# A place for tile 3's squares on ScalarE, and dense picks that rank 136 sums for 256

### What does this kernel compute?

```python
h = h + jnp.concatenate([o_mla, o_gdn], axis=-1) @ w_out[i]
n2 = rmsnorm(h, ln2_w[i])
h = h + peer_ffn(n2, ...)

# in peer_ffn
q = (xt @ w_q).reshape(T, PEER_HEADS, 2, PEER_HALF)
scores = jnp.einsum('thpd,hpnd->thpn', q, sub_keys)
s_top, i_top = lax.top_k(scores, PEER_TOPK)                 # 16 per half, sorted
cand = s_top[:, :, 0, :, None] + s_top[:, :, 1, None, :]    # 16 x 16 sums
f_s, f_i = lax.top_k(cand.reshape(T, PEER_HEADS, 256), PEER_TOPK)
gates = jax.nn.softmax(f_s, axis=-1)
# out = sum over picked experts e of gates * gelu(x . u[e]) * v[e]
```

### What does the change do?

ScalarE's squares and root of tile 3 (`rms(3)`, `root(3)`) move from ahead of head 1 to behind its first three rows, the place at which VectorE has the residual of tile 3. Dense picks form 136 sums in place of 256: all 16 of the second half with the best of the first, and the best 8 of the second half with each of the other 15. `decode` turns these ranks into the pair of keys with three instructions more. The gathered tiles' ranking stays at 256.

```diff
+SHORT = TOPK + 8 * (TOPK - 1)
...
+        RANK8 = CAND[:, 0:P].rearrange("p (h k) -> p h k", k=TOPK)
...
             act.wait_ge(sem("out_mm"), T)
-            rms(3)
-            root(3)
             for g in range(1, 2 * PH):
                 for s in range(TOPK):
+                    if (g, s) == (1, 3):
+                        rms(3)
+                        root(3)
                     row_weight(g, s)
...
-            def sixteen(t, h, besti):
+            def sixteen(t, h, besti, short=False):
...
-                v.tensor_tensor(c3(CAND), over_cols(TOPS[:, 0:TOPK], TOPK), over_rows(TOPS[:, TOPK:2 * TOPK], TOPK), ALU.add)
-                v.drain()
-                v.max(BEST[:, 0:8], CAND)
-                v.drain()
-                v.match_replace(CAND2, BEST[:, 0:8], CAND, LOWEST)
-                v.max_index(besti[:, 0:8], BEST[:, 0:8], CAND)
-                v.drain()
-                v.max(BEST[:, 8:16], CAND2)
-                v.drain()
-                v.max_index(besti[:, 8:16], BEST[:, 8:16], CAND2)
+                if short:
+                    v.tensor_scalar(CAND[:, 0:TOPK], TOPS[:, TOPK:2 * TOPK], TOPS[:, 0:1], None, ALU.add)
+                    v.tensor_tensor(CAND[:, TOPK:SHORT].rearrange("p (i j) -> p i j", j=8), over_cols(TOPS[:, 1:TOPK], 8),
+                                    over_rows(TOPS[:, TOPK:TOPK + 8], TOPK - 1), ALU.add)
+                else:
+                    v.tensor_tensor(c3(CAND), over_cols(TOPS[:, 0:TOPK], TOPK), over_rows(TOPS[:, TOPK:2 * TOPK], TOPK),
+                                    ALU.add)
+                cand, cand2 = (ap[:, 0:SHORT if short else TOPK * TOPK] for ap in (CAND, CAND2))
+                v.drain()
+                v.max(BEST[:, 0:8], cand)
+                v.drain()
+                v.match_replace(cand2, BEST[:, 0:8], cand, LOWEST)
+                v.max_index(besti[:, 0:8], BEST[:, 0:8], cand)
+                v.drain()
+                v.max(BEST[:, 8:16], cand2)
+                v.drain()
+                v.max_index(besti[:, 8:16], BEST[:, 8:16], cand2)
...
-                sixteen(t, h, RANK[t][:, TOPK * h:TOPK * (h + 1)])
+                sixteen(t, h, RANK[t][:, TOPK * h:TOPK * (h + 1)], short=True)
...
-                v.tensor_scalar(ij[:, :, 0, :], rank, 4, None, ALU.logical_shift_right)
-                v.tensor_scalar(ij[:, :, 1, :], rank, TOPK - 1, None, ALU.bitwise_and)
+                v.tensor_scalar(ij[:, :, 0, :], rank, 3, None, ALU.logical_shift_right)
+                v.tensor_scalar(ij[:, :, 1, :], rank, 7, None, ALU.bitwise_and)
                 v.drain()
                 v.tensor_copy(RANKF[t], RANKIJ[t])
+                v.drain()
+                ijf = RANKF[t].rearrange("p (h w k) -> p h w k", w=2, k=TOPK)
+                v.tensor_scalar(RANK8, ijf[:, :, 0, :], 1.0, 8.0, ALU.is_equal, ALU.mult)
+                v.drain()
+                v.tensor_tensor(ijf[:, :, 1, :], ijf[:, :, 1, :], RANK8, ALU.add)
+                v.tensor_scalar(ijf[:, :, 0, :], ijf[:, :, 0, :], 1.0, 0.0, ALU.subtract, ALU.max)
                 v.drain()
```

### Where does the old version spend its time?

One profiled execution on the slowest core, in us unless ns is written; L12 is line 12 of the kernel. 1 busy time (PEld: TensorE's weight loads), 2 busy tenths in 40 slices (PEclk: granted clock), 3 DMA queues, 4 the chain that ended last, 5 costly groups with the idle time before them and its releaser, 6 DMA issues.

```text
span 1851.6 us, 20420 instructions
## 1 busy us (share of the span) xinstructions
PE 1683.7 (91%) x7114; PEld 1146.5 (62%) x7114; DVE 1196.8 (65%) x2712; ACT 454.1 (25%) x1073; POOL 423.7 (23%) x400
## 2 busy tenths in 40 slices
PE   6999799998867698679689999999999999999994
PEld 3454587787535586656456666666666666666662
DVE  4623444533478799888786767667677666775665
ACT  3213122222131232255341122122211211221112
POOL 0000545435013011012121122322222222222221
PEclk9999799999989899889899999999999999999997
DMA  8000000003148233348579999999999999999996
GB/s 329 1 1 1 1 1 1 1 1 148 69 167 346 100 135 140 135 172 342 215 270 364 398 390 390 389 376 383 420 384 380 396 381 412 389 369 406 370 380 230
DMA packets 80552, 452.75 MB, mean 245 GB/s; under 512 B 7361, under 2 KB 12737, under 8 KB 38977
## 3 DMA queue, kind: packets, MB, share of 16 engines
q0 software_dynamic: 36992, 268.46, 36.8%
q1 hardware_dynamic: 43456, 182.98, 25.2%
HBM read 440.92 MB, written 10.49 MB: 244 GB/s over the span
## 4 chain that ended last, share of the span: by engine, by line
PE 31%; DMA 31%; DVE 21%; issue 9%; ACT 4%; POOL 2%; DVEq 1%; ACTq 0%; POOLq 0%; SPq 0%
DMA R<-in_uv_rows,SMALL 31%; DVE H L1489 6%; PE PS L762 4%; PE PS L1663 4%; PE PS L1623 3%; PE PS L909 3%; PE PS L917 2%; PE PS L921 2%; PE PS L1656 2%; DVE R L1463 2%; PE PS L790 1%; PE PS L772 1%; PE PS L738 1%; PE PS L1595 1%; ACT R1A L1128 1%
## 5 line engine op out<-in xcount | busy, mean ns | idle before, releaser
L1121 POOL DMA_INDIRECT R<-in_uv_rows,SMALL x256 | 280.2, 1095 | 1086.9 <-DVE H L1489 687.2
L1692 PE MATMUL PS<-R,R1B 128*128 128x512 f32 x1024 | 451.6, 594 | 7.7 <-DMA R<-in_peer_v 7.7
L1678 PE MATMUL PS<-MIXT,R 128*128 128x256 f32 x2048 | 456.5, 379 | 0.0
L1678 PEld LDWEIGHTS PS<-MIXT,R 128*128 128x128 f32 x2048 | 387.0, 190 | 77.2 <-issue 28.9
L1692 PEld LDWEIGHTS PS<-R,R1B 128*128 128x128 f32 x1024 | 195.1, 191 | 228.8 <-issue 216.4
L1489 DVE SCALAR_TENSOR_TENSOR H<-R,SMALL,H 128x1024 f32<-128x1024 f32 x208 | 266.5, 1281 | 4.2 <-ACT SMALL L1128 3.7
L1463 DVE CUSTOM_DVE_ANT_1 R<-R,MIXT 128x1024 f32<-128x1024 f32 x128 | 156.7, 1224 | 168.8 <-DMA R<-in_uv_rows,SMALL 168.4
L1175 ACT ACTIVATE SMALL<-SMALL 128x1 f32<-128x1 f32 x256 | 51.9, 203 | 750.3 <-DVE SMALL L1463 750.2
L1463 DVE CUSTOM_DVE_ANT_0 R<-R,R1B 128x1024 f32<-128x1024 f32 x128 | 156.3, 1222 | 101.6 <-DMA R<-in_uv_rows,SMALL 100.0
L1663 PE MATMUL PS<-R,MIXT 128*128 128x512 f32 x192 | 102.9, 663 | 41.6 <-ACT MIXT L1128 41.6
L1656 PEld LDWEIGHTS PS<-R 128*128 128x128 f32 x512 | 70.3, 201 | 51.6 <-DVE R L1456 34.0
(11 more groups left out here) (269 smaller groups left out, 1959.6 us busy)
## 6 DMA issues: line engine op xcount, KB each, us to landing
R<-in_u_keys SPq DMA_DIRECT2D x64, 1024.0 KB, 9.4
R<-in_peer_v SPq DMA_DIRECT2D x64, 1024.0 KB, 10.5
R1A<-in_peer_wq SPq DMA_DIRECT2D x2, 4096.0 KB, 21.0
g_spill<-R1A SPq DMA_DIRECT2D x2, 4096.0 KB, 17.1
CONST<-g_spill SPq DMA_DIRECT2D x16, 512.0 KB, 13.1
R1A<-in_w_in SPq DMA_DIRECT2D x4, 1152.0 KB, 9.6
R1A<-in_w_out SPq DMA_DIRECT2D x2, 2048.0 KB, 10.2
R<-in_uv_rows,SMALL POOLq DMA_INDIRECT x256, 9.0
```

Source lines behind the costliest of these rows:

```text
L1121: pool.indirect_dma_start(ROW[r % RN], None, uv_rows, bass.IndirectOffsetOnAxis(ap=EXPERT[g % 3][:, s:s + 1], axis=0)) \
L1678: ins = mm(PS[:, 4 + n % 4, 2 * P * i:2 * P * (i + 1)], u[:, i, k, :], N2TD[:, k, :], start=k == 0, stop=k == KD - 1)
L1692: ins = mm(PS[:, 2 * c + half, :], w[:, i, c, :], vd[:, i, 512 * half:512 * half + 512], start=False, stop=n == PAIRS - 1 and i == 1)
```

### How fast was the old version?

| what | before |
| --- | --- |
| time, median of 3 runs | 1851.19 us (1846.96 to 1854.88) |
| the profiled execution's own time | 1853.4 us |
| its span | 1851.6 us |
| PE busy | 1683.7 us (91%) |
| DVE busy | 1196.8 us (65%) |
| ACT busy | 454.1 us (25%) |
| POOL busy | 423.7 us (23%) |
| mean granted TensorE clock | 0.957 |
| chain that ended last | PE 31%, DMA 31%, DVE 21%, issue 9%, ACT 4% |

### Faster or slower?

The kernel now needs 0.85% less time.

The changed kernel took 1836.61 us (median of 8 runs, 1833.09 to 1841.90) where the kernel before took 1851.40 us (8 runs). The ratio is 0.9915, 95% interval 0.9895 to 0.9934: 14.8 us less, against a forecast of 14.2.

The account below looks back on a forecast made before the run. The prediction had VectorE set the pace in the second head's 16 rows. Minus 6.4, plus 1, minus 10.4 and plus 1.8 us made 14 us less: 1851.2 to 1837 us, range 1829 to 1847.

Parts of the forecast that it names:

- The late fifth row goes: Second head: VectorE's 6.42 us stop ahead of the fifth row's dot, for a gathered row, disappears: minus 6.4 us.
- Sixteen picks 0.65 us shorter each: Second head's dense picks: five scans each, about 0.13 us less per scan at 120 columns fewer: minus 10.4 us.
- The sums, now split in two instructions: In the dense picks on VectorE: splitting the sums in two instructions comes out even.
- Three more instructions in each of two decodes: Two decodes on VectorE: three instructions more in each, some 0.3 us apiece with drains: plus about 1.8 us.
- A longer wait of VectorE for tile 3's squares: Second head: squares stand behind a query's copy, so VectorE's wait grows from 1.27 to about 2 us: plus 1 us.
- The spreading shifts whole: Stages after the second head, four engines in lockstep: should start earlier as a whole, keeping the 14 us.
- the full sweep keeps the gain: Sweep: TensorE, busy 294.4 of 298 us, does the same work from an earlier start, so the gain stays.
- a lower granted clock in the spreading or the sweep: Strongest rival: TensorE without its 25 us pause clocks lower; 1% gives about 1846 us, 2% 1855; no separate chance.
- the second half of the query weights: Less grave rival: earlier gathers share DMA engines with these weights, delaying queries: about 1841 us; no separate chance.
- its two large terms: Second head on VectorE: the fifth row's vanished wait, minus 6.4 us, and the shorter dense picks, minus 10.4 us.

### Why was the prediction right?

The main cause, stated outright: VectorE's stretch over the sixteen rows of the second head shrank from 170.81 to 156.28 us, 14.5 us. VectorE no longer waits for two late rows there, and each of its sixteen dense picks is 0.63 us shorter. What comes behind began that much earlier and showed no cost of its own. The medians say 14.8 us (1851.40 to 1836.61), the forecast 14.2 (1851.2 to 1837).

Term by term:

- *The late fifth row goes, because ScalarE no longer stands at tile 3's squares in front of the first row's weight: minus 6.4 us.* Right. The wait was 6.42 us and is gone; TensorE's sum of the first row starts 4.1 us behind that row's dot in place of 29.6. With the squares moved alone, and the picks left wide, the kernel took 1843.58 us (ratio 0.9964), and the stretch was 7.1 us shorter. The sum had missed a second wait of 0.61 us at the twelfth row, which went too. In the trace of before the first row's dot was done at 588.3 us and its weight was made at 615.6, behind the squares, of which it needs nothing. That is in line with the Trainium skill (PSUM — Partial Sum Buffer, section Engine vs sequencer instructions), by which the queues of ScalarE, VectorE and GpSimd are strict FIFO.
- *Sixteen picks 0.65 us shorter each: minus 10.4 us.* The size was right, 0.63 us each or 10.1 us, since every scan of 136 columns is 0.125 us shorter than one of 256. The sums, now split in two instructions, were said to come out even and did: 0.48 us from their first start to the first scan, both times.
- *Three more instructions in each of two decodes: plus 1.8 us.* It was 1.96 us: from a decode's first shift to its first compare it is 1.78 us in place of 0.80.
- *A longer wait of VectorE for tile 3's squares, about plus 1 us.* It was 0.70 us (1.97 in place of 1.27), for the reason given: the squares stand behind the copy of a query that TensorE ended at 607.9 us.

These measured terms make 6.42 + 0.61 + 10.1 - 1.96 - 0.70, 14.5 us, and the stretch gives 14.5.

- *The spreading shifts whole and the full sweep keeps the gain.* Right for the spreading, 206.4 and 206.7 us. The sweep took 883.0 and 879.0 us in the two profiles, and 882.8 to 889.1 us in three kernels whose sweep is the same code, so its 4.0 us less can't be told from what it moves without an edit.
- *The way it could most gravely have gone wrong, a lower granted clock in the spreading or the sweep for a TensorE that does not pause.* It did not come: the clock was 1.00 over the first 29 us of the second head (0.64 before, with TensorE nearly idle), 0.93 and 0.92 in the two halves of the spreading (0.91 and 0.92 before) and 0.99 in the sweep both times. It was lower only in the last 68.5 us of the second head, 0.84 against 0.91, where TensorE was busy 39.48 us (48.43 of 69.0 before) and VectorE waited for no other engine, so it cost nothing there. Nor did the second half of the query weights, whose load now shares the DMA engines with the earlier gathers, come late: the DMA share over the first 29 us rose from 0.60 to 0.88, and the first query that needs these weights took 7.15 us, the others 7.07.

What the forecast passed over is that its two large terms are not independent. It priced the picks on VectorE as if nothing else bounded those rows. In the kernel before TensorE was busy 73.00 of the 73.00 us behind its late start, with queries of about 7 us ahead of the sums that free the row buffers, and so it was nearly as slow as VectorE. With the picks shortened and the squares left in their old place the kernel took 1850.58 us, a ratio of 0.9995 (0.9970 to 1.0020): the stretch lost 3.0 us instead of 8, as VectorE ran into rows that came late: 5.4 us of waits at the eleventh and twelfth (0.6 before), and 7.35 us at the fifth (6.42 before). The squares' new place gives TensorE the lead that the quicker picks then use up. With the squares behind one row in place of three, TensorE paused 15.4 us, and 3.2 us of waits for those same rows came back (1838.41 us, stretch 158.31). The sum came out because both parts were made together, and that part of its success is luck: by its own terms the picks alone would have brought 8.6 us, where the stretch lost 3.0 and the time showed no difference.

The chances (0.80 for faster by over 0.5%) suit the measured 0.85%, whose interval of 0.66 to 1.05% lies wholly above the bound.

### What carries over to other kernels?

A wait early in an in-order queue costs what stands behind it: ask of each blocking instruction which later ones need nothing of it, and whose buffers they would free. Saving time on the engine that sets the pace pays only as far as the second engine's slack; where a window shows that one busy in full (73.00 of 73.00 us here), look for its idle stretch just before, and price the two changes as a pair. Where the 16 best sums of two sorted lists of 16 are wanted, 136 of the 256 suffice: the sum of the i-th and the j-th best has i times j less one others that are at least as large, so from i = 2 on only j up to 8 can be among the 16. To judge a change of under 1% from a profile, cut the span at instructions around the edit: here the spans differed by 20.3 us, the edited stretch by 14.5.

### What did the runs show that I had not expected?

ScalarE changes its tables twice around tile 3's squares, and each change held it for 1.29 us from the load's start to the next activation (609.57 to 610.86 and 611.08 to 612.37 us in the changed kernel):

```profile
609.57 1.28 ACT L1130 ACT_TABLE_LOAD   x1
610.86 0.20 ACT L1130 ACTIVATE SMALL<-SMALL 128x1 f32<-128x1 f32 x1
611.08 1.28 ACT L1177 ACT_TABLE_LOAD   x1
612.37 0.20 ACT L1177 ACTIVATE SMALL<-SMALL 128x1 f32<-128x1 f32 x1
```

The Trainium skill (ScalarE: Activation LUTs, section What ACT_TABLE_LOAD costs) puts a switch at about 2.66 us with its drain. By this case's lines it is half of that, and the measurement decides. VectorE waits only for the squares, which stand in front of the first load, so neither load is in its 1.97 us.

After a pause TensorE's sum of the next row, four matmuls, took almost twice as long: 3.56 us after 25.42 us of idle time (before), 3.78 after 15.36 (squares behind one row), and in the changed kernel itself 3.50 after only 1.91 us:

```profile
634.63 3.50 PE L1681 MATMUL PS<-R,MIXT 128*128 128x512 f32 x4 [1.91 <-ACT MIXT L1130]
```

The same four take 1.88 us when TensorE comes straight from a query. Over these three sums the granted clock was 0.54, 0.50 and 0.55, close to the lower of its two levels (1.2 GHz), and for the query behind each of them it was 1.00 (2.4 GHz).
